# Down projection of the small expert passes: tokens stationary, weights moving, bias as a row

## Chip, cores and metric

The kernel runs on one core of a Trainium2 chip. The metric is the device time of one execution in microseconds (us); less is better. Of runs of a kernel the median is given.

## What is computed

One transformer block on 1024 tokens of width 1024, all in float32: a modulated RMS norm, two kinds of attention, an output projection, and then a mixture of experts: each token goes to 4 of 32 experts, and each expert is a gate/up projection, a clamped SwiGLU and a down projection. The change is in the last part:

```python
def one_block(args):                        # up to 128 tokens of one expert
    tok, wgt, e = args
    xb = t[tok]
    act = clamped_swiglu(xb @ w_gate_up[e] + b_gate_up[e])
    y = act @ w_down[e] + b_down[e]         # (tokens, 1024) @ (1024, 1024)
    return y * wgt[:, None]
...
x = x + gt2 * y                             # gt2: one factor for each of the 1024 columns
return rms_norm(x, g_final)
```

4096 pairs of token and expert are 128 for each expert on average.

## The kernel before

The experts are sorted by how many tokens they have, and each is worked off in one pass of fixed size. `RANK_CAP` holds the sizes: 17 passes of 184 down to 136 tokens (ranks 0 to 16, "wide" here), then 15 of 128 tokens ("narrow"). `NMAIN` = 31 passes are written out, and passes beyond them run in a `Fori` loop on every engine, whose number of turns `n_more` is read from a table; for this input it is one turn, so there are 32 passes, 15 of them narrow.

A pass `i` with `n` tokens goes as follows.

- SyncE (`load_weights`, L1220 to L1228) loads 12 pieces of 256 columns, 1 MB each: 8 of gate/up, 4 of down. Each piece has one slot in SBUF, and the piece of the next pass is issued when TensorE has finished with the slot in this pass. So each piece has most of a pass to arrive. The queue is in order.
- TensorE computes gate and up for `j` = 0 to 7: 16 matmuls each, weights stationary, the transposed tokens `xT` moving (`n` columns). VectorE and ScalarE turn each `j` into a slice of `actT` (L1408 to L1416, L1379): features on the partitions, tokens along the free axis.
- TensorE transposes the tokens of the next pass (`turn_x`, L1290, three groups before the down projection and one inside it). They must have been gathered by then (`s_gx`, L1322).
- The down projection, for `m_` = 0 to 7: 8 matmuls each (L1335), again with a 128x128 block of weights stationary and `actT` moving. Its output has features on the partitions, so bias and `gt2` are one value for each partition, and VectorE applies both in one operation as it copies PSUM into `yT` (L1421).
- To be scattered to token rows, `yT` must be turned back: `turn_y` (L1294, matmul L1301) does half 0 after `m_` = 5 and half 1 after `j` = 0 of the next pass. ScalarE copies each half into `y` and multiplies by the router's weight (`put_y`, L1373).
- GpSimd waits for both halves (`s_ye`, L1247), scatters `y` into `x_acc` with an add, waits until it has landed, loads the list of rows for two passes on (`rows_of`, L1239), and, once that has landed, gathers the tokens of the next pass but one step ahead (`gather`, L1243). This is one chain on one engine: scatter, list, gather; TensorE needs the gather at `turn_x`.

float32 matmuls appear in the profile as two instructions each: the 64 matmuls of a down projection are 128 rows of L1335. Each has its weight load, shown under PEld; PEld rows of a pass follow each other without gaps, so differences of their starts give what each group took.

Of the kernel before, what the change touches and what calls it, by code (L numbers as in the profile page):

```python
# [9 lines left out]
ALU = mybir.AluOpType  # L10
# [132 lines left out]
def hybrid_block(nc, x, c, positions, w_ada, b_ada, g_norm1, w_in, g_q_norm, w_uq, g_kv_norm, w_ukv,  # L143
# [17 lines left out]
    with ExitStack() as ctx:  # L161
# [621 lines left out]
        with nc.Block() as block:  # L783
# [210 lines left out]
            def _(v):  # L994
# [191 lines left out]
        up_t, at = carve(arena, at, CAP)  # L1186
        sig_t, at = carve(arena, at, CAP)
        idx, at = carve(arena, at, 2, 2, 2)
        assert at <= ARENA - kept_free, at
        idx, wgt = idx.bitcast(I32), idx  # L1190

# [2 lines left out]
             "s_gx s_xte s_gu s_gev s_gate s_sigd s_actd s_yt s_yev s_ytr s_ye s_yfree "  # L1194
             "s_sc s_be s_tr s_v3 s_xz s_go").split())
        s_ix = [sem("s_ix0"), sem("s_ix1")]

        def blocks_of(n):

# [15 lines left out]
        with nc.Block() as block:  # L1215
            @block.sync
            def _(sp):
                sp.dma_start(bias_e.rearrange("p a n -> p (a n)"), bias_scr).then_inc(s_be, 16)

                def load_weights(i):  # L1220
                    e = pass_value(sp, i, 0, NE - 1)
                    for q in range(NW):

                        if q < NJ:
                            sp.wait_ge(s_gu, (i - 1) * 8 + JP * q + JP)
                        else:
                            sp.wait_ge(s_yt, (i - 1) * 8 + MP * (q - NJ) + MP)
                        sp.dma_start(w_slot[q], w_piece(e, q)).then_inc(s_wd[q], 16)  # L1228

                for r in range(1, NMAIN):  # L1230
                    load_weights(r)
                with sp.Fori(0, n_more(sp)) as l:
                    load_weights(l + NMAIN)

            @block.gpsimd
            def _(pool):
# [48 lines left out]
            def _(pe):  # L1285
# [19 lines left out]
                def one_pass(i, n, n_before, n_next):  # L1305
                    first = isinstance(i, int) and i == 0
                    for j in range(KD):
# [9 lines left out]
                                m = pe.matmul(bank[j % 4][:, half * 256:half * 256 + n], w_slot[j // JP][:, k, lo:lo + 255:2],  # L1317
                                              xT[:, k, 0:n], start=(k == 0), stop=(k == KD - 1))
                        m.then_inc(s_gu, 1)
                        if j == 0 and n_before:  # L1320
                            turn_y(i - 1, 1, n_before)
                    pe.wait_ge(s_gx, gathered(i + 1))  # L1322
                    for g in range(3):
                        pe.wait_ge(s_gev, i * 8 + g + 5)
                        turn_x(g, n_next)
                    for m_ in range(KD):
                        if m_ % MP == 0:
                            pe.wait_ge(s_wd[NJ + m_ // MP], i * 16 + 16)
# [12 lines left out]
                        if m_ == 5:  # L1341
                            turn_y(i, 0, n)

                pe.wait_ge(s_gx, gathered(0))
                for g in range(4):
                    turn_x(g, RANK_CAP[0])
                for r in range(NMAIN):
                    one_pass(r, RANK_CAP[r], RANK_CAP[r - 1] if r else 0, RANK_CAP[r + 1])
                turn_y(NMAIN - 1, 1, RANK_CAP[NMAIN - 1])
                with pe.Fori(0, n_more(pe)) as l:  # L1350
                    one_pass(l + NMAIN, P, 0, P)
                    turn_y(l + NMAIN, 1, P)

            @block.scalar
            def _(act):
# [10 lines left out]
                def put_y(i, half, par, n, rows_in=0):  # L1366
                    if half == 0:
                        act.wait_ge(s_ix[par], rows_in)
                        if not isinstance(i, int) or i:
                            act.wait_ge(s_yfree, i)  # L1370
                    for b, rows_ in blocks_of(n):
                        act.wait_ge(s_ytr, i * 4 + 2 * half + b + 1)
                        act.activation(y[0:rows_, b, half * 512:(half + 1) * 512], bank[6 + b][0:rows_, :], ACT.Copy,  # L1373
                                       scale=wgt[0:rows_, par, b, 1:2]).then_inc(s_ye, 2 // len(blocks_of(n)))

                def one_pass(i, par, n, n_before, n_next, rows_in):
                    for j in range(KD):
                        act.wait_ge(s_gate, i * 8 + j + 1)
                        act.activation(sig_t[:, 0:n], gate_t[:, 0:n], ACT.Sigmoid, scale=SWISH).then_inc(s_sigd, 1)  # L1379
                        if j == 1 and n_before:  # L1380
                            put_y(i - 1, 1, 1 - par, n_before)
                    take_x(i + 1, range(4), n_next)
                    put_y(i, 0, par, n, rows_in)

                take_x(0, range(4), RANK_CAP[0])
                for r in range(NMAIN):
                    one_pass(r, r % 2, RANK_CAP[r], RANK_CAP[r - 1] if r else 0, RANK_CAP[r + 1], loaded(r))
                put_y(NMAIN - 1, 1, (NMAIN - 1) % 2, RANK_CAP[NMAIN - 1])
                with act.Fori(0, n_more(act)) as l:
                    one_pass(l + NMAIN, HERE, P, 0, P, l * 16 + loaded(NMAIN))  # L1390
                    put_y(l + NMAIN, 1, HERE, P)

            @block.vector
            def _(v):
                PER = 1 + KD
                v.memset(yT, 0.0)
                v.wait_ge(s_be, 16)

                def one_pass(i, n):
                    e = pass_value(v, i, 0, NE - 1)  # L1400
                    link = Chain(v, s_v3, i * PER)
                    if not (isinstance(i, int) and i == 0):
# [2 lines left out]
                    for j in range(KD):  # L1405
# [9 lines left out]
                        v.wait_ge(s_sigd, i * 8 + j + 1)  # L1415
                        v.tensor_tensor(actT[:, j, 0:n], up_t[:, 0:n], sig_t[:, 0:n], ALU.mult).then_inc(s_actd, 1)  # L1416
                        v.wait_ge(s_actd, i * 8 + j + 1)
                    for m_ in range(KD):
                        v.wait_ge(s_yt, i * 8 + m_ + 1)

# [2 lines left out]
                    assert link.done == PER  # L1423

                for r in range(NMAIN):
                    one_pass(r, RANK_CAP[r])
                with v.Fori(0, n_more(v)) as l:
                    one_pass(l + NMAIN, P)


        at = base
# [73 lines left out]
```

## Time and profile before

| | us |
|---|---|
| median of 3 runs | 2730.4 (2725.97 to 2733.56) |
| the profiled execution | 2709.38 |
| its span | 2707.7 |
| PE busy | 2460.5 (91%) |
| PEld busy | 2137.7 (79%) |
| VectorE busy | 973.5 (36%) |
| ScalarE busy | 499.1 (18%) |
| 16 DMA engines, share of the hardware queue | 55.3% |

A busy PE is not PE at its peak; the share is over stages with different limits. The expert passes run from about 978 us to 2667 us of the span, the narrow ones from about 1954 us. GB/s is what the DMA engines moved; the DMA share is how much of the time their packets were in work.

### The profile page before, as it was taken

Reading aid. Unit: us, or ns where it says so; the run is one execution under the profiler, and the core shown is the slowest. Engines: PE = TensorE matmul, PEld = TensorE weight load, DVE = VectorE, ACT = ScalarE, POOL = GpSimd, SP = SyncE. Lnnn points to the kernel's source line nnn. Section 1 sums busy time; section 2 is a strip of 40 time slices with the busy share of each in tenths; the row PEclk is TensorE's granted clock in tenths of the full one; section 3 lists DMA queues with packets and bytes.
Section 4 is the critical chain, followed back from the end, with each engine's and each line's share of the span. In section 5 each row is a group of like instructions: output and inputs, shape, how many; then the busy total and the mean of one; then the engine's idle time right before and its main releaser. Section 6 shows DMA issues by size and latency. Waiting matters only on the chain. (4 is left out here: it accounts for less than half of the span.)

```text
span 2707.7 us, 42501 instructions
## 1 busy us (share of the span) xinstructions
PE 2460.5 (91%) x16554; PEld 2137.7 (79%) x16554; DVE 973.5 (36%) x2849; ACT 499.1 (18%) x1267; POOL 224.5 (8%) x266
## 2 busy tenths in 40 slices
PE   5999998899998359999999999989999999999993
PEld 3555555566666259999999999989999999999993
DVE  2555555666665312222222222222222222222222
ACT  1122123333333011111111111111111111111112
POOL 0000000100000000000110001110010000001011
PEclk8999997899999679999999999999999999999997
DMA  9222223110110277777888777887889999999973
GB/s 333 75 78 72 81 69 129 34 34 34 34 34 24 102 241 226 232 240 243 245 262 245 224 245 239 250 264 222 265 271 290 284 300 287 300 286 292 292 231 140
DMA packets 471824, 524.60 MB, mean 194 GB/s; under 512 B 14110, under 2 KB 441716, under 8 KB 471644
## 3 DMA queue, kind: packets, MB, share of 16 engines
q1 hardware_dynamic: 458540, 484.47, 55.3%
q0 software_dynamic: 13104, 37.64, 6.2%
q8 instruction: 124, 2.03, 0.3%
q14 instruction: 56, 0.46, 0.1%
HBM read 482.89 MB, written 39.17 MB: 193 GB/s over the span
## 5 line engine op out<-in xcount | busy, mean ns | idle before, releaser
L1317 PE MATMUL scores<-arena 128*128 128x128 f32 (+11 forms) x8192 | 1033.5, 288 | 0.5 <-issue 0.5
L1317 PEld LDWEIGHTS scores<-arena 128*128 128x128 f32 x8192 | 1027.6, 196 | 0.8 <-issue 0.8
L1335 PE MATMUL bank<-arena 128*128 128x128 f32 (+11 forms) x4096 | 523.7, 287 | 0.0
L1335 PEld LDWEIGHTS bank<-arena 128*128 128x128 f32 x4096 | 514.4, 194 | 0.0
L1408 DVE TENSOR_SCALAR arena<-scores,arena 128x128 f32<-128x128 f32 (+11 forms) x256 | 93.3, 364 | 710.8 <-PE scores L1317 710.8
L1421 DVE TENSOR_SCALAR arena<-bank,arena 128x128 f32<-128x128 f32 (+11 forms) x256 | 108.5, 424 | 495.6 <-PE bank L1335 495.6
L1379 ACT ACTIVATE arena<-arena 128x128 f32<-128x128 f32 (+11 forms) x256 | 82.2, 321 | 1049.5 <-DVE arena L1408 1049.5
L502 PE MATMUL scores<-arena 128*128 128x512 f32 (+2 forms) x512 | 185.5, 523 | 3.1 <-ACT arena L569 3.1
L1250 POOL DMA_INDIRECT x_acc<-arena x49 | 77.1, 1574 | 1154.6 <-ACT arena L1373 1149.5
L502 PEld LDWEIGHTS scores<-arena 128*128 128x128 f32 x512 | 97.1, 191 | 85.9 <-issue 57.8
L1290 PE MATMUL scores<-arena 128*128 128x128 f32 x400 | 66.4, 312 | 95.9 <-DMA arena<-x_hat,arena 95.6
L1362 ACT ACTIVATE arena<-scores,arena 128x128 f32<-128x128 f32 (+11 forms) x264 | 103.4, 467 | 207.7 <-PE scores L1290 207.0
L959 ACT ACTIVATE arena<-scores,arena 128x128 f32<-128x128 f32 (+7 forms) x128 | 94.8, 740 | 231.9 <-DVE arena L1023 229.9
L1290 PEld LDWEIGHTS scores<-arena 128*128 128x128 f32 x400 | 53.8, 161 | 102.0 <-DMA arena<-x_hat,arena 101.9
L918 PE MATMUL bank<-arena 128*128 128x512 f32 x256 | 116.4, 608 | 2.1 <-issue 1.3
L1373 ACT ACTIVATE arena<-bank,arena 128x512 f32<-128x512 f32 x98 | 62.6, 674 | 247.2 <-PE bank L1301 247.2
L890 PEld LDWEIGHTS bank<-arena 128*128 128x128 f32 x432 | 51.4, 146 | 64.1 <-DVE arena L1033 41.5
L1023 DVE TENSOR_REDUCE arena<-scores 128x1 f32<-128x128 f32 (+7 forms) x128 | 97.0, 758 | 4.5
L918 PEld LDWEIGHTS bank<-arena 128*128 128x128 f32 x256 | 48.3, 194 | 58.9 <-issue 57.3
L890 PE MATMUL bank<-arena 128*128 128x128 f32 x432 | 69.6, 289 | 25.6 <-DVE arena L1033 24.0
L1410 DVE TENSOR_SCALAR arena<-scores,arena 128x128 f32<-128x128 f32 (+11 forms) x256 | 90.9, 355 | 0.0
L1414 DVE SCALAR_TENSOR_TENSOR arena<-arena 128x128 f32<-128x128 f32 (+11 forms) x256 | 78.5, 307 | 27.0 <-DVE arena L1410 0.5
(234 smaller groups left out, 1821.8 us busy)
## 6 DMA issues: line engine op xcount, KB each, us to landing
arena<-in_w_gate_up_dram SPq DMA_DIRECT2D x256, 1024.0 KB, 7.1
arena<-in_w_down_dram SPq DMA_DIRECT2D x128, 1024.0 KB, 5.0
arena<-in_w_ada_dram SPq DMA_DIRECT2D x33, 512.0 KB, 4.0
arena<-in_x_dram SPq DMA_DIRECT2D x17, 512.0 KB, 4.3
arena<-in_w_ada_dram SPq DMA_DIRECT2D x4, 2048.0 KB, 15.9
arena<-in_w_in_dram SPq DMA_DIRECT2D x3, 2048.0 KB, 21.3
x_acc<-arena SPq DMA_DIRECT2D x10, 512.0 KB, 2.9
x_hat<-arena SPq DMA_DIRECT2D x10, 512.0 KB, 2.9
```

Of the source, the lines that this page charges most:

```text
L502: m = pe.matmul(bank[b][:, 0:n], hT[:, k, :], win[:, k, lo:lo + n], start=(k == 0), stop=(k == KD - 1))
L890: m = pe.transpose(b[:, (k - g) * P:(k - g + 1) * P], exps_of(n, k * P, (k + 1) * P), ident)
L918: m = pe.matmul(b[:, :], oT[:, k, :], wout[:, k, h * 512:(h + 1) * 512], start=(k == 0), stop=(k == KD - 1))
L959: act.activation(exps_of(n, 0, kw), scores_of(n, 0, kw), ACT.Exp, bias=nmax[:, n % 8:n % 8 + 1], scale=1.0, accum_out=sums[:, n % 8:n % 8 ...
L1023: v.tensor_reduce(nmax[:, n % 8:n % 8 + 1], scores_of(n, 0, kw), AX_X, ALU.max, negate=True).then_inc(s_max, 1)
L1290: m = pe.transpose(bank[g][:, (2 * kk + b) * P:(2 * kk + b + 1) * P], xg[:, b, (2 * g + kk) * P:(2 * g + kk + 1) * P], ident)
L1317: m = pe.matmul(bank[j % 4][:, half * 256:half * 256 + n], w_slot[j // JP][:, k, lo:lo + 255:2], xT[:, k, 0:n], start=(k == 0), stop=(k == ...
L1335: m = pe.matmul(bank[4 + m_ % 2][:, 0:n], w_slot[NJ + m_ // MP][:, k, lo:lo + P], actT[:, k, 0:n], start=(k == 0), stop=(k == KD - 1))
L1362: m = act.activation(xT[:, k, 0:n], bank[g][:, kk * CAP:kk * CAP + n], ACT.Identity, bias=sh2[:, k:k + 1], scale=a2[:, k:k + 1])
L1408: v.tensor_scalar(gate_t[:, 0:n], b[:, 0:n], bc[:, 0, j:j + 1], LIMIT, ALU.add, ALU.min).then_inc(s_gate, 1)
L1410: v.tensor_scalar(up_t[:, 0:n], b[:, 256:256 + n], bc[:, 1, j:j + 1], 1.0 + LIMIT, ALU.add, ALU.min).then_inc(s_gev, 1)
L1421: v.tensor_scalar(yT[:, m_, 0:n], bank[4 + m_ % 2][:, 0:n], bc[:, 2, m_:m_ + 1], gt2[:, m_:m_ + 1], ALU.add, ALU.mult).then_inc(s_yev, 1)
```

## The change

In passes of at most 128 tokens the roles of the down projection's operands are swapped: for each weight piece `q` and each `k`, `actT[:, k, 0:n]` is stationary and the 256 columns of the piece move. So 32 matmuls of 256 columns replace 64 of 128, and the output has tokens on the partitions; two pieces fill one PSUM bank (banks 4 and 5). VectorE adds the bias and multiplies by the router's weight and by `gt2` in two operations of 512 columns for each half, straight into `y`. `turn_y` and `put_y` are left out for these passes, and so is the wait of each group on the copy of the one before. Since bias and `gt2` now lie along the free axis, they must be in all partitions: the bias row of the expert is loaded for each narrow pass with its 4 KB row repeated to 128 partitions (512 KB in SBUF), and `gt2` is spread once, ahead of the first pass, by eight VectorE operations, two matmuls with `ones` and two copies. The calls behind the last pass and behind the loop's pass for `turn_y` and `put_y` go.

```diff
@@ sync @@
+                def load_bias(i):
+                    e = pass_value(sp, i, 0, NE - 1)
+                    e = bass.ds(e, 1)
+                    sp.wait_ge(s_yev, i * 8)
+                    sp.dma_start(bdb, b_down[0, e].broadcast_to((P, D))).then_inc(s_bd, 16)
+
                 for r in range(1, NMAIN):
                     load_weights(r)
+                    if RANK_CAP[r] <= P:
+                        load_bias(r)
                 with sp.Fori(0, n_more(sp)) as l:
                     load_weights(l + NMAIN)
+                    load_bias(l + NMAIN)
@@ tensor, one_pass @@
-                        if j == 0 and n_before:
+                        if j == 0 and n_before > P:
                             turn_y(i - 1, 1, n_before)
...
+                    if n <= P:
+                        pe.wait_ge(s_yev, i * 8)
+                        for q in range(ND):
+                            pe.wait_ge(s_wd[NJ + q], i * 16 + 16)
+                            for k in range(KD):
+                                if q == 0:
+                                    pe.wait_ge(s_actd, i * 8 + k + 1)
+                                m = pe.matmul(bank[4 + q // 2][0:n, (q % 2) * 256:(q % 2) * 256 + 256], actT[:, k, 0:n],
+                                              w_slot[NJ + q][:, k, :], start=(k == 0), stop=(k == KD - 1))
+                            m.then_inc(s_yt, MP)
+                            if q == 0:
+                                pe.wait_ge(s_gev, i * 8 + 8)
+                                turn_x(3, n_next)
+                        return
@@ tensor, ahead of the passes @@
+                pe.wait_ge(s_gt1, 1 + 2 * KD)
+                for h in range(2):
+                    m = pe.matmul(bank[6 + h][:, :], ones, ysum[:, h, :], start=True, stop=True)
+                m.then_inc(s_gt1T, 1)
+                pe.wait_ge(s_gt1ev, 4)
                 pe.wait_ge(s_gx, gathered(0))
...
-                turn_y(NMAIN - 1, 1, RANK_CAP[NMAIN - 1])
                 with pe.Fori(0, n_more(pe)) as l:
                     one_pass(l + NMAIN, P, 0, P)
-                    turn_y(l + NMAIN, 1, P)
@@ scalar, one_pass @@
-                        if j == 1 and n_before:
+                        if j == 1 and n_before > P:
                             put_y(i - 1, 1, 1 - par, n_before)
                     take_x(i + 1, range(4), n_next)
-                    put_y(i, 0, par, n, rows_in)
+                    if n > P:
+                        put_y(i, 0, par, n, rows_in)
@@ vector @@
+                for k in range(KD):
+                    v.tensor_scalar(ysum[:, k // 4, (k % 4) * P:(k % 4 + 1) * P], ident, gt2[:, k:k + 1], None,
+                                    ALU.mult).then_inc(s_gt1, 1)
+                v.wait_ge(s_gt1T, 2)
+                for h in range(2):
+                    v.tensor_copy(gt2b[:, h * 512:(h + 1) * 512], bank[6 + h][:, :]).then_inc(s_gt1ev, 1)
                 v.memset(yT, 0.0)
+                v.wait_ge(s_gt1ev, 4)
...
+                    if n <= P:
+                        v.wait_ge(s_bd, (i - NWIDE) * 16 + 16 if isinstance(i, int) else biases_in)
+                        v.wait_ge(s_ix[par], rows_in)
+                        v.wait_ge(s_yfree, i)
+                        for h in range(2):
+                            v.wait_ge(s_yt, i * 8 + 4 * h + 4)
+                            v.tensor_tensor(ysum[:, h, :], bank[4 + h][:, :], bdb[:, h * 512:(h + 1) * 512],
+                                            ALU.add).then_inc(s_yev, 4)
+                            v.wait_ge(s_yev, i * 8 + 4 * h + 4)
+                            v.scalar_tensor_tensor(y[:, 0, h * 512:(h + 1) * 512], ysum[:, h, :], wgt[:, par, 0, 1:2],
+                                                   gt2b[:, h * 512:(h + 1) * 512], ALU.mult, ALU.mult).then_inc(s_ye, 2)
+                        assert link.done == PER
+                        return
```

## Rows read from the trace of the kernel before

**Rows 1.** Busy time by stretch: length, busy us of each engine, PEclk, DMA share, GB/s

```profile
2300.00:2400.00 100.00, 99.36 (x855) 98.99 (x855) 28.45 (x90) 14.01 (x38) 6.99 (x7) 1.00 0.94 292
```

**Rows 2.** Timeline, weight loads of one narrow pass: start us, length us, group

```profile
2334.75 3.85 PEld L1317 LDWEIGHTS scores<-arena 128*128 128x128 f32 x32
...
2338.51 0.48 PEld L1301 LDWEIGHTS bank<-arena 128*128 128x128 f32 x4
...
2338.95 26.57 PEld L1317 LDWEIGHTS scores<-arena 128*128 128x128 f32 x224
...
2366.22 0.64 PEld L1290 LDWEIGHTS scores<-arena 128*128 128x128 f32 x6 [0.69 <-DMA arena<-x_hat,arena]
...
2366.82 3.65 PEld L1335 LDWEIGHTS bank<-arena 128*128 128x128 f32 x32
...
2370.39 0.25 PEld L1290 LDWEIGHTS scores<-arena 128*128 128x128 f32 x2
...
2370.61 7.22 PEld L1335 LDWEIGHTS bank<-arena 128*128 128x128 f32 x64
...
2378.20 3.65 PEld L1335 LDWEIGHTS bank<-arena 128*128 128x128 f32 x32
...
2381.77 3.88 PEld L1317 LDWEIGHTS scores<-arena 128*128 128x128 f32 x32
```

**Rows 3.** Timeline, VectorE's first operation of passes 18 and 31

```profile
2006.96 0.18 DVE L1404 TENSOR_SCALAR arena<-arena 128x24 f32 x1 [0.36 <-DVE arena L1421]
...
2618.76 0.18 DVE L1404 TENSOR_SCALAR arena<-arena 128x24 f32 x1 [1.30 <-issue]
```

**Rows 4.** Waits, 2000 to 2600 us: waiting, released by: total us, times, longest

```profile
PEld scores L1290 <- DMA arena<-x_hat,arena: 7.7, 11, 1.7
```

**Rows 5.** Timeline, down projection with 136 moving columns, TensorE

```profile
1890.20 7.60 PE L1335 MATMUL bank<-arena 128*128 128x136 f32 x64
1897.64 1.03 PE L1301 MATMUL bank<-arena 128*128 128x128 f32 x8
```

**Rows 6.** Timeline, single weight loads beside 512 moving columns, 14 in all

```profile
896.97 0.19 PEld L918 LDWEIGHTS bank<-arena 128*128 128x128 f32 x1 [0.24 <-issue]
...
902.55 0.19 PEld L918 LDWEIGHTS bank<-arena 128*128 128x128 f32 x1 [0.24 <-issue]
```

**Rows 7.** Timeline, VectorE on 512 columns from PSUM

```profile
903.67 0.69 DVE L1095 TENSOR_TENSOR arena<-bank,arena 128x512 f32<-128x512 f32 x1 [6.57 <-PE bank L918]
```

**Rows 8.** Timeline, from the last copy of y to the next gather, same pass

```profile
2343.70 0.67 ACT L1373 ACTIVATE arena<-bank,arena 128x512 f32<-128x512 f32 x1
...
2345.18 1.65 POOL L1250 DMA_INDIRECT x_acc<-arena  x1 [31.39 <-ACT arena L1373]
...
2360.44 0.99 POOL L1243 DMA_INDIRECT arena<-x_hat,arena  x1 [6.91 <-issue]
```

**Rows 9.** Timeline, end of pass 30 and entry of the loop

```profile
2617.51 0.42 PEld L1301 LDWEIGHTS bank<-arena 128*128 128x128 f32 x4 [0.70 <-DVE arena L1421]
...
2618.70 30.37 PEld L1317 LDWEIGHTS scores<-arena 128*128 128x128 f32 x256 [0.78 <-issue]
```

**Rows 10.** Timeline, VectorE spreading another factor by the same code, and the experts' first transposes

```profile
409.04 1.65 DVE L1000 TENSOR_SCALAR arena<-arena 128x128 f32<-128x128 f32 x8
...
414.57 1.29 DVE L1003 COPY arena<-bank 128x512 f32<-128x512 f32 x2 [3.87 <-PE bank L858]
...
978.24 3.27 PEld L1290 LDWEIGHTS scores<-arena 128*128 128x128 f32 x16 [45.05 <-DMA arena<-x_hat,arena]
```

**Rows 11.** DMA issues: KB each, median us to landing; and GB/s in 40 slices of 2355:2375

```profile
arena<-in_w_gate_up_dram SPq DMA_DIRECT2D x103, 1024.0 KB, 7.1
...
arena<-in_g_final_dram SPq DMA_DIRECT2D x1, 512.0 KB, 4.5
...
GB/s 385 373 352 313 333 301 342 356 334 297 262 360 373 367 375 371 377 403 336 360 299 307 324 313 254 203 272 375 365 367 373 197 119 121 199 289 387 383 383 334
```

**Rows 12.** Timeline, TensorE waiting for the gather in pass 17

```profile
1988.71 0.88 PE L1290 MATMUL scores<-arena 128*128 128x128 f32 x6 [3.92 <-DMA arena<-x_hat,arena]
```

More of the change, by code:

```diff
@@ L1188, in hybrid_block @@
         idx, at = carve(arena, at, 2, 2, 2)
+        gt2b, at = carve(arena, at, D)
+        bdb, at = carve(arena, at, D)
+        ysum, at = carve(arena, at, 2, 512)
         assert at <= ARENA - kept_free, at
@@ L1196, in hybrid_block @@
         s_ix = [sem("s_ix0"), sem("s_ix1")]
+        s_bd = sem("s_bd")
         def blocks_of(n):
@@ L1368, in put_y @@
                         act.wait_ge(s_ix[par], rows_in)
-                        if not isinstance(i, int) or i:
+                        if i:
                             act.wait_ge(s_yfree, i)
@@ L1387, in _ @@
                     one_pass(r, r % 2, RANK_CAP[r], RANK_CAP[r - 1] if r else 0, RANK_CAP[r + 1], loaded(r))
-                put_y(NMAIN - 1, 1, (NMAIN - 1) % 2, RANK_CAP[NMAIN - 1])
                 with act.Fori(0, n_more(act)) as l:
                     one_pass(l + NMAIN, HERE, P, 0, P, l * 16 + loaded(NMAIN))
-                    put_y(l + NMAIN, 1, HERE, P)
             @block.vector
@@ L1395, in _, with one_pass @@
                 PER = 1 + KD
+                for k in range(KD):
[4 more added lines that the diff above has]
+                    v.tensor_copy(gt2b[:, h * 512:(h + 1) * 512], bank[6 + h][:, :]).then_inc(s_gt1ev, 1)
                 v.memset(yT, 0.0)
+                v.wait_ge(s_gt1ev, 4)
                 v.wait_ge(s_be, 16)
-                def one_pass(i, n):
+                def one_pass(i, n, par, rows_in, biases_in=0):
                     e = pass_value(v, i, 0, NE - 1)
@@ L1425, in _ @@
                 for r in range(NMAIN):
-                    one_pass(r, RANK_CAP[r])
+                    one_pass(r, RANK_CAP[r], r % 2, loaded(r))
                 with v.Fori(0, n_more(v)) as l:
-                    one_pass(l + NMAIN, P)
+                    one_pass(l + NMAIN, P, HERE, l * 16 + loaded(NMAIN), l * 16 + 16 * (NMAIN - NWIDE + 1))
         at = base
```

## The prediction

> **What bounds the kernel now.** I read the busy time by stretch first, to see which engine is full in the stage that the change touches: in a stretch of narrow passes TensorE is busy 99.36 us of 100, at a granted clock of 1.00 (its 2.4 GHz level), VectorE 28.45, ScalarE 14.01, GpSimd 6.99, and the DMA engines' share is 0.94 [rows 1]. So there are two candidates, TensorE and the DMA. The timeline of the weight loads separates them. They stand almost without a gap, so differences of their starts are what each group costs [rows 2]; one pass, from 2334.75 to 2381.77, is 47.02 us:
> - gate/up: 3.76 + 27.27, in which 0.69 us is a wait for the gathered tokens
> - transposes of x: 0.60 + 0.22
> - down: 3.57 + 7.15 + 3.57 = 14.29, or 111.6 ns for each of its 128 instructions (for the 7.15 take 2378.20 - 2370.61 = 7.59 less the 0.44 of a y half)
> - transposes of y: two halves of 0.44, the one beside `j` = 0 seen directly.
> The sum is 47.0. Nothing in it waits for weights: a piece lands 7.1 us after its issue [rows 11], and it is wanted about 47 us after, so some 37 to 40 us are in hand. The waits show the gather as the only DMA that TensorE waits for, 7.7 us in the 600 us that hold the turn of x of passes 18 to 29 [rows 4]. The marks of VectorE at the start of passes 18 and 31 give the mean period: 611.8 us for 13 passes, 47.06 us [rows 3]. So the narrow stage is TensorE's, plus half a microsecond of gather per pass. Whatever leaves TensorE's stream there shortens the kernel by the same amount; whatever leaves ScalarE or VectorE gives nothing by itself.
>
> **The change, part by part.**
>
> *y is no longer turned.* 2 x 0.44 = 0.88 us of TensorE leaves each of 15 passes [rows 2]: 13.2 us. The last of these halves is in the tail, where they and ScalarE's copy are replaced by two VectorE operations of 512 columns; the chain to the last scatter there comes out within half a microsecond of the old one less its 0.44, and I count nothing more.
>
> *32 matmuls of 256 columns for 64 of 128.* The moving columns in all are the same; what can be saved is what each instruction costs beyond its columns. No row has 256. Two widths stand on either side: 64 instructions with 136 columns take 1897.64 - 1890.20 = 7.44 us, 116.25 ns each [rows 5]; with 512 columns weight loads start every (902.55 - 896.97)/13 = 429.2 ns [rows 6]. The line between them is 0.832 ns a column and gives 216.1 ns at 256. The new down projection is 64 x 216.1 = 13.83 us against 14.29, 0.46 less; 15 passes, 6.9 us. The ends: 429.2/2 = 214.6 ns gives 0.56 a pass; two times 111.6 = 223.2 gives none. A weight load takes the 111.6 ns of a slot in today's stream, half of the new slot, and stays hidden. I take 6.9, from 0 to 8.4.
>
> *The waits between groups* (`s_yev`, one group behind) are gone; the tiling shows no gap at them, so nothing. The new `s_yev` wait ahead of the down projection asks for the previous pass's last copy, made 30 us before.
>
> *The gather comes earlier.* Today `y` is complete at 2343.70 + 0.67 = 2344.37, the scatter starts 0.81 later at 2345.18, 10.4 us into the pass, and the gather is issued at 2360.44 [rows 8]; its data reach TensorE at 2366.22, 0.69 too late [rows 2]. After the change `y` is complete once VectorE has done its two operations behind the last group: about 0.2 us of drain, 0.69 for the bias from PSUM [rows 7], and for the second, all in SBUF, I take 0.69 as well. With the 0.81 that is 2.4 us into the next pass, 8.0 earlier, and scatter, list and gather, which follow one another, all move with it. The gather then lands 7 us ahead of its need, even though `turn_x` comes 0.44 earlier. So the wait goes in passes 18 to 31: its 7.7 us [rows 4], of which a little is only the weight side waiting while TensorE still drains; I take 7, between 5 and 7.7. Pass 17 keeps its 3.92 us [rows 12], for its gather stands behind the scatter of wide pass 16, whose `y` is still turned in pass 17.
>
> *The end of pass 30.* The second half of y there stands between the pass and the loop, and its wait of 0.70 for the copy [rows 9] goes with it: 0.7. The 0.78 of loop entry stays.
>
> *VectorE.* Eight copies of y become four operations of 512 columns; behind the pass stand 1.4 us, then the bias columns (0.18), and its first gate copy is due 3.8 us into the pass. Hidden; the cover gone would cost TensorE the excess only. ScalarE loses work that nobody waits for any more.
>
> *The bias row.* One more DMA for each narrow pass, on SyncE behind the pass's 12 pieces, waiting for the previous pass's second bias addition, some 0.9 us into the pass. Behind it in the queue is the first piece of the next pass, which waits for `j` = 0 anyway, 3.8 us in: nobody is held up. VectorE wants it 30 us later; the nearest row, `g_final` spread over 128 partitions by the same kind of DMA, lands in 4.5 us [rows 11]. On the path: 0. What it costs the DMA engines is the third rival.
>
> *Spreading gt2.* The same code spread the attention's factor earlier: from 409.04 to 414.57 + 1.29 = 415.86, 6.8 us [rows 10]. Ahead of the experts it starts at about 966 and ends at about 973; TensorE gets its first tokens at 978.24, after 45.05 us of idleness [rows 10]. Hidden, with 5 us to spare; 0, and not more than 2 should the copies slip.
>
> Sum: 13.2 + 6.9 + 7 + 0.7 = 27.8 us, 1.0%. Against the profiled execution's 2709.4 that is 2681.6. The median of the runs shown is 21 us above that execution, and the trace doesn't say where; should part of it be gather waits in narrow passes, the change takes them too. I subtract from the median: 2730.4 - 27.8 = 2702.6.
>
> **The rivals.**
>
> *A. Only the turn of y counts.* Each 256-column instruction costs as much as two of 128, and the gather, now beside the bias row and earlier weight traffic, is not on time more often than now. For it: no row has 256 columns, and the gather has landed late in most narrow passes. Against it: the line between 136 and 512. 13.2 + 0.7 = 13.9 us: 2716.5.
>
> *B. The runs' extra 21 us are gather waits* in the narrow passes, say half of them. Then the gain is 38: 2692. For it, the wait is the one thing in the stage that depends on memory latency. Against it, wide passes wait for it far more (3.92 and the like), and they keep it.
>
> *C. The DMA becomes the bound.* The share is 0.94 of 47.02, 44.2 us of a pass [rows 1]. With the bias row, which takes a little over 2 us of the engines if half of its 4.5 us landing is transfer, it is 46.4, more than the 45.0 that TensorE then needs (47.02 - 0.69 - 0.88 - 0.46). If the share is real capacity, the period in the end is 46.4. But it is not the bound at once: 1.4 us a pass, 21 us after 15 passes, is less than the 37 us in hand. And the 292 GB/s of this stage are no ceiling: slices go up to 403 [rows 11]; the stage's traffic, 292 GB/s x 47.02 us = 13.7 MB a pass, plus 0.5, over 45.0 us is 316 GB/s. If it did bind from the first pass, the gain would be 15 x 0.6 + 0.7 = 10 us: 2720.
> By the Trainium skill, DMA: Bandwidth & Descriptors, section Specifications, the limit of HBM for one core is about 358 GB/s; an estimate from it is 14.2 MB / 358 GB/s = 40 us a pass, which leaves the DMA unbound. The share in [rows 1] says 46 where this says 40, and slices above 358 stand in [rows 11]; the sum above holds with either.
>
> *D. Slower.* The scatter (which reads and writes `x_acc`), the bias row and the first pieces of the next pass now meet in the first microseconds of a pass. If this stretches the chain from scatter to gather by more than its 7 us of margin, TensorE waits at `turn_x` again, and longer than now. The price is seen in pass 17: 3.92 us [rows 12]. At 14 passes, 14 x 3.92 = 55 less the 20.8 of the first and second part is 34 us slower: 2765. It decides once the chain, 21 us today from scatter to tokens, takes over 28 us, and gives a net loss from 30. Against it: one row more on 14.2 MB.
>
> *E. It does not do what it says*: the stationary load of `actT` is not hidden and a group takes longer than before. A load would have to exceed 216 ns of slot; today it fits 111.6. No change or slightly above: 2728.
>
> **How the numbers follow.** The forecast 0.66 (its own range, with the ends of the parts, 20 to 30 us, and some 4 us of spread of a median: 2697 to 2713); A 0.12; B 0.08; C 0.06; D 0.05; E 0.03. The range reaches over A and B: 2690 to 2718. What a measurement of this kernel can tell from no change is about 0.3%, 8 us: below 2722 is faster. Forecast, A and B are, and most of C: 0.91. Same: E and a part of C, 0.04. Slower: D, 0.05.
>
> **What would show it.** In the new trace: L1301 absent from narrow passes; new down rows of 256 columns whose 32 loads of two pieces span 6.9 us; a pass period of 45.0 us from VectorE's marks; no wait of TensorE for `x_hat` from pass 18 on, the scatter starting 2 to 3 us into the pass; the bias landing in under 10 us; pass 17 still waiting; and the first transposes still at about the same distance behind the gather's list. Wrong would be: a period of 46.2 or more with TensorE stalled on the gather (A, D), waits for weights (C), or wide passes that have changed, for no edit touches them except ahead of pass 0.

## The result, and the profile after

| | before | after |
|---|---|---|
| median, us | 2728.2 (4 runs, 2714.5 to 2733.6) | 2686.7 (4 runs, 2682.9 to 2695.9) |
| ratio | | 0.9851 (95% interval 0.9821 to 0.9882) |
| profiled execution, us | 2709.4 | 2683.3 |
| its span, us | 2707.7 | 2681.7 |
| PE busy, us | 2460.5 | 2444.6 |
| PEld busy, us | 2137.7 | 2094.2 |
| ScalarE busy, us | 499.1 | 479.0 |

The changed kernel is faster by 41.5 us, where 27.8 was forecast, and its median lies 3.3 us under the range. The two profiled executions differ by 26.1 us. So the first question is which of these two numbers is the change. Ratios are of fast runs: two executions of the kernel before, at 3417.8 and 8953.9 us, were slow ones and stand in no ratio.

The same stretch of narrow passes as in [rows 1]; columns are length, busy us of PE, PEld, DVE, ACT and POOL, PEclk, DMA share and GB/s:

```profile
2300.00:2400.00 100.00, 100.00 (x744) 96.48 (x743) 27.96 (x84) 11.38 (x34) 6.93 (x6) 1.00 1.03 320
```

TensorE now has no idle time at all there, at the same granted clock. The DMA share has gone from 0.94 to 1.03, and the rate from 292 to 320 GB/s (rival C of the prediction had estimated 316). One pass of TensorE's matmuls, in place of [rows 2]:

```profile
2309.48 0.82 PE L1303 MATMUL scores<-arena 128*128 128x128 f32 x6
2310.14 3.63 PE L1346 MATMUL bank<-arena 128*128 128x256 f32 x16
2313.61 0.38 PE L1303 MATMUL scores<-arena 128*128 128x128 f32 x2
2313.82 10.54 PE L1346 MATMUL bank<-arena 128*128 128x256 f32 x48
2324.20 0.98 PE L1330 MATMUL scores<-arena 128*128 128x128 f32 x7
```

The down projection is (2313.61 - 2310.14) + (2324.20 - 2313.82) = 3.47 + 10.38 = 13.85 us, 216.4 ns an instruction, where 216.1 was read off the line between 136 and 512 columns. No transposes of y, and the first transpose of x carries no wait. VectorE's marks at the start of passes 18 and 31, in place of [rows 3]:

```profile
2011.21 0.18 DVE L1440 TENSOR_SCALAR arena<-arena 128x24 f32 x1
...
2596.84 0.18 DVE L1440 TENSOR_SCALAR arena<-arena 128x24 f32 x1 [0.97 <-issue]
```

585.6 us for 13 passes, where the kernel before took 611.8. The twelve that are followed by another written-out pass take 44.96 to 45.00 us each; 45.0 was forecast. The last holds the entry of the loop (45.92). TensorE, however, enters the loop without a gap: its matmuls of pass 30 end where those of pass 31 begin, where [rows 9] has waits of 0.70 and 0.78 us and half a turn of y between them.

```profile
2592.74 1.46 PE L1346 MATMUL bank<-arena 128*128 128x256 f32 x6
2594.04 30.42 PE L1330 MATMUL scores<-arena 128*128 128x128 f32 x256
```

GpSimd's chain, in place of [rows 8], now starts 2.9 us into the pass (first gate/up load at 2279.01):

```profile
2280.30 0.75 DVE L1463 SCALAR_TENSOR_TENSOR arena<-arena 128x512 f32<-128x512 f32 x1
...
2281.86 1.64 POOL L1263 DMA_INDIRECT x_acc<-arena  x1 [27.49 <-DVE arena L1463]
...
2292.35 0.77 POOL L1252 DMA_DIRECT2D arena<-table  x1 [8.86 <-issue]
...
2298.64 0.98 POOL L1256 DMA_INDIRECT arena<-x_hat,arena  x1 [5.52 <-DMA arena<-table]
```

The scatter starts half a microsecond later than forecast (2.9 us into the pass for 2.4), and the chain itself has grown. From scatter to gather it takes 14.1 us before and 16.9 after (medians over 12 passes of the two traces). The landing times of the stage show where: the scatter takes 8.7 us to land, where it took 6.4 in the same stretch of before, and the gather 7.2, where it took 6.7. Before:

```profile
x_acc<-arena POOLq DMA_INDIRECT x13, 6.4
...
arena<-x_hat,arena POOLq DMA_INDIRECT x13, 6.7
```

After:

```profile
arena<-in_w_gate_up_dram SPq DMA_DIRECT2D x104, 1024.0 KB, 8.7
...
arena<-in_b_down_dram SPq DMA_DIRECT2D x14, 512.0 KB, 7.0
x_acc<-arena POOLq DMA_INDIRECT x14, 8.7
arena<-x_hat,arena POOLq DMA_INDIRECT x13, 7.2
```

The gather issued at 2298.64 lands by about 2306, and TensorE wants it at 2309.4: some 3.5 us of margin where the forecast had 7. Pass 17 still waits, 3.83 us.

One wide pass has changed too, though no edit touches it. Pass 16 takes 54.4 us from mark to mark where it took 51.3: its wait for the gather is 1.4 us longer, and the 32 loads behind it run at a lowered clock. Before, then after:

```profile
1936.82 0.64 PEld L1290 LDWEIGHTS scores<-arena 128*128 128x128 f32 x6 [3.34 <-DMA arena<-x_hat,arena]
1937.43 3.79 PEld L1335 LDWEIGHTS bank<-arena 128*128 128x128 f32 x32
...
1938.53 0.64 PEld L1303 LDWEIGHTS scores<-arena 128*128 128x128 f32 x6 [4.78 <-DMA arena<-x_hat,arena]
1939.14 5.45 PEld L1362 LDWEIGHTS bank<-arena 128*128 128x128 f32 x32
```

The four traces of the changed kernel, this one and three below, have 53.9 to 54.4 us for it, the three of before 51.3 to 53.0. The new down projection is not the cause: the kernel before with another order on GpSimd in narrow passes alone has 54.2 too. What the cause is stays open.

Ahead of the first pass, in place of [rows 10]: the spreading of `gt2` is over at 971.7, the first transposes follow at 977.6, as before.

```profile
964.56 2.30 DVE L1426 TENSOR_SCALAR arena<-arena 128x128 f32<-128x128 f32 x8 [30.92 <-PEq L783]
...
970.38 1.29 DVE L1430 COPY arena<-bank 128x512 f32<-128x512 f32 x2 [3.53 <-PE bank L1373]
...
977.60 3.65 PE L1303 MATMUL scores<-arena 128*128 128x128 f32 x16 [7.25 <-DMA arena<-x_hat,arena]
```

### The profile page after: what moved, and what is told of

Same layout as the page of the kernel before. It is cut to its first block and busy times, and to the rows that moved or that the text cites. A ratio compares the mean times of both kernels' runs of the same rounds, so it can differ in the third digit from the quotient of the medians.

```text
span 2681.7 us, 40329 instructions
## 1 busy us (share of the span) xinstructions
PE 2444.6 (91%) x15478; PEld 2094.2 (78%) x15478; DVE 971.0 (36%) x2799; ACT 479.0 (18%) x1237; POOL 224.4 (8%) x266
## 5 line engine op out<-in xcount | busy, mean ns | idle before, releaser
L1362 PE MATMUL bank<-arena 128*128 128x136 f32 (+10 forms) x2176 | 302.3, 299 | 0.0
L1362 PEld LDWEIGHTS bank<-arena 128*128 128x128 f32 x2176 | 296.8, 196 | 0.0
L1346 PE MATMUL bank<-arena 128*128 128x256 f32 x960 | 214.5, 381 | 0.0
L1346 PEld LDWEIGHTS bank<-arena 128*128 128x128 f32 x960 | 181.0, 191 | 24.7
L1470 DVE TENSOR_SCALAR arena<-bank,arena 128x136 f32<-128x136 f32 (+10 forms) x136 | 59.3, 436 | 314.6 <-PE bank L1362 314.6
L1303 PE MATMUL scores<-arena 128*128 128x128 f32 x400 | 66.4, 313 | 54.0 <-DMA arena<-x_hat,arena 53.9
L890 PEld LDWEIGHTS bank<-arena 128*128 128x128 f32 x432 | 51.8, 147 | 64.3 <-DVE arena L1033 41.7
L918 PEld LDWEIGHTS bank<-arena 128*128 128x128 f32 x256 | 48.6, 195 | 59.3 <-issue 57.7
## 6 DMA issues: line engine op xcount, KB each, us to landing
arena<-in_w_in_dram SPq DMA_DIRECT2D x3, 2048.0 KB, 21.8
```

Of the source, the lines that this page charges most:

```text
L890: m = pe.transpose(b[:, (k - g) * P:(k - g + 1) * P], exps_of(n, k * P, (k + 1) * P), ident)
L918: m = pe.matmul(b[:, :], oT[:, k, :], wout[:, k, h * 512:(h + 1) * 512], start=(k == 0), stop=(k == KD - 1))
L1303: m = pe.transpose(bank[g][:, (2 * kk + b) * P:(2 * kk + b + 1) * P], xg[:, b, (2 * g + kk) * P:(2 * g + kk + 1) * P], ident)
L1346: m = pe.matmul(bank[4 + q // 2][0:n, (q % 2) * 256:(q % 2) * 256 + 256], actT[:, k, 0:n], w_slot[NJ + q][:, k, :], start=(k == 0), stop=( ...
L1362: m = pe.matmul(bank[4 + m_ % 2][:, 0:n], w_slot[NJ + m_ // MP][:, k, lo:lo + P], actT[:, k, 0:n], start=(k == 0), stop=(k == KD - 1))
```

## Experiments

### Repeats, and the parts of TensorE's work

The two kernels once more, unchanged.

> The kernel before, unchanged, for a second profile. Theory 1 (the profiled execution of before was a quick one, and usual executions wait longer for the gather in narrow passes): ratio 1.00 to the kernel before, and a profile whose span is above 2707.7 us with more gather wait in passes 18 to 31 than the first profile's 7.7 us, or, if it is as quick as the first, about the same wait. Theory 2 (the usual executions are slower in the wide passes or ahead of them, where the change does nothing): the marks of passes 18 and 31 lie 611.8 us apart as before, within 2 us, whatever the span.

Measured: 2726.8 us, ratio 1.0001 (0.9975 to 1.0028). The profiled execution was 2713.8 us; its marks:

```profile
2008.30 0.18 DVE L1404 TENSOR_SCALAR arena<-arena 128x24 f32 x1 [0.35 <-DVE arena L1421]
...
2623.19 0.18 DVE L1404 TENSOR_SCALAR arena<-arena 128x24 f32 x1 [1.31 <-issue]
```

614.9 us for the 13 passes, 3.1 more than in the first trace, in a span 4.4 us longer. By the letter that is theory 1's side, with theory 2's 2 us missed by 1.1. But this execution too was one of the quickest, 13 us under the median, so what a usual one loses is not yet told.

> The changed kernel, unchanged, for a ratio with its interval on the chip of the other runs. Theory 1: ratio 0.985 (0.982 to 0.988), since the narrow passes keep a period of 45.0 us in every execution. Theory 2: ratio 0.990, the 26 us between the two first profiles, and the earlier larger ratio was scatter of wide passes. Both: period 44.97 us from pass 18 on, no gather wait there.

Measured: 2694.0 us, ratio 0.9884 (0.9856 to 0.9911), that is 33.7 us of difference in the medians; period 44.97 us again. Between the two theories' numbers.

Then the 256 columns by themselves:

```diff
-                            for k in range(KD):
...
-                                m = pe.matmul(bank[4 + q // 2][0:n, (q % 2) * 256:(q % 2) * 256 + 256], actT[:, k, 0:n],
-                                              w_slot[NJ + q][:, k, :], start=(k == 0), stop=(k == KD - 1))
+                            for hf in range(2):
+                              for k in range(KD):
...
+                                m = pe.matmul(bank[4 + q // 2][0:n, (q % 2) * 256 + hf * P:(q % 2) * 256 + hf * P + P], actT[:, k, 0:n],
+                                              w_slot[NJ + q][:, k, hf * P:hf * P + P], start=(k == 0), stop=(k == KD - 1))
```

> The changed kernel, tokens stationary, but each weight piece moves as two times 128 columns, so 128 instructions again in place of 64. If the price of an instruction beyond its columns is what the 256 columns saved: 111.6 ns each, down projection 14.3 us instead of 13.8, period 45.4 to 45.5 us, 7 us over 15 passes: ratio 0.0025 above the changed kernel's. If the 256-column instruction has no part in the gain: period 44.97 unchanged.

Measured: 2700.3 us, ratio 0.9902 (0.9863 to 0.9941). Two neighbouring marks of its trace:

```profile
2205.74 0.18 DVE L1441 TENSOR_SCALAR arena<-arena 128x24 f32 x1
2251.16 0.18 DVE L1441 TENSOR_SCALAR arena<-arena 128x24 f32 x1
```

The period is 45.42 to 45.45 us, so 256 columns for twice 128 are worth 0.46 us a pass, as forecast. Its down loads span (2238.26 - 2234.69) + (2249.20 - 2238.48) = 14.29 us, the 111.6 ns each of [rows 2]:

```profile
2234.69 3.65 PEld L1347 LDWEIGHTS bank<-arena 128*128 128x128 f32 x32
2238.26 0.25 PEld L1303 LDWEIGHTS scores<-arena 128*128 128x128 f32 x2
2238.48 10.80 PEld L1347 LDWEIGHTS bank<-arena 128*128 128x128 f32 x96
2249.20 2.91 PEld L1330 LDWEIGHTS scores<-arena 128*128 128x128 f32 x24
```

So at 128 columns it makes no difference to the price which operand is stationary. The gate/up matmuls, of 128 columns too, cost more, 118.5 ns each by [rows 2], (3.76 + 26.58) / 256; their weights are read with a stride of 2, which no run varied.

And the turns of y, put back as transposes that wait for nobody:

```diff
+                def spare_turn(b):
+                    for k in range(4):
+                        pe.transpose(bank[b][:, k * P:(k + 1) * P], ident, ident)
...
+                        elif j == 0 and n_before:
+                            spare_turn(7)
...
+                            if q == 2 and not (isinstance(i, int) and i == NWIDE):
+                                spare_turn(6)
```

> The changed kernel with the two half turns of y put back as 2 x 4 transposes of the identity that nobody reads (bank 7 behind slice 0, bank 6 behind the third weight piece; in the loop's pass only the second). If a half is worth 0.44 us of TensorE's stream: period 44.97 + 0.88 = 45.85 us, 12 us in all, ratio 0.0045 above the changed kernel's. If they were worth more for another reason (waits for the copy of y): period under 45.85 here, since these wait for nobody.

Measured: 2703.2 us, ratio 0.994 (0.992 to 0.9961); period 45.84 to 45.87, 0.88 above the changed kernel's. The changed kernel on the same chip, a third time:

> The changed kernel, unchanged, beside the run with early gather in narrow passes. Ratio to before 0.985 to 0.988 by the two measurements so far; period 44.97 us.

Measured: 2689.8 us, ratio 0.9889 (0.9857 to 0.9921). The spare turns cost 13.4 us in the medians, 0.0051 in the ratio, with 12 expected.

### The gather chain

The scatter released as late as before the change:

```diff
                     pool.wait_ge(s_ye, i * 4 + 4)
+                    if isinstance(i, int) and n <= P:
+                        pool.wait_ge(s_actd, (i + 1) * 8 + 2)
                     pool.sem_inc(s_go, 1)
```

> The changed kernel, but GpSimd holds the scatter of each narrow pass until VectorE has finished gate/up slice 1 of the next pass, which is about when it was released before the change (10.4 us into the pass). If the earlier chain is what took the gather wait away: the chain of 21 us ends at 31.4 us into the pass, the transposes are due at 30.3, so the period is 46.0 to 46.3 us and 14 passes lose 14 to 18 us: ratio 0.991 to 0.993. If the wait went for another reason (no turn of y beside the copies): period 45.0, ratio as the changed kernel's.

Measured: 2736.0 us, ratio 1.0043 (1.0023 to 1.0063): slower than the kernel before, with all of TensorE's savings still in it. The direction was as expected; the loss against the changed kernel beside it, 42 us in the medians, is two to three times the 14 to 18 expected. From 2029 to 2660 us TensorE waits for the gather in every pass, 27.7 us in all:

```profile
PEld scores L1305 <- DMA arena<-x_hat,arena: 27.7, 13, 4.9
```

and the longer of these waits bring the clock down with them. This is a pass of 52.19 us, its mean granted clock 0.93, and in it the 16 loads behind a wait of 4.71 us, which take 5.27 us where they take 3.34 at full clock:

```profile
2121.05:2173.24 52.19, 47.67 (x330) 45.23 (x329) 12.61 (x38) 5.49 (x16) 3.39 (x3) 0.93 0.88 272
```

```profile
2154.16 1.14 PEld L1305 LDWEIGHTS scores<-arena 128*128 128x128 f32 x6 [4.71 <-DMA arena<-x_hat,arena]
2155.28 5.27 PEld L1348 LDWEIGHTS bank<-arena 128*128 128x128 f32 x16
```

Three causes add up: TensorE reaches `turn_x` 0.4 us earlier in the pass, the chain is longer (16.0 us from scatter to gather in this trace, 14.1 in the first of before), and the clock. Passes 18 to 30 take 623.9 us, 38.3 more than in the changed kernel, of which 27.7 are waits. The early release is thus a condition of the whole gain.

What stretched the chain:

```diff
-                    if RANK_CAP[r] <= P:
+                    if r == NWIDE:
                         load_bias(r)
...
                     load_weights(l + NMAIN)
-                    load_bias(l + NMAIN)
...
-                        v.wait_ge(s_bd, (i - NWIDE) * 16 + 16 if isinstance(i, int) else biases_in)
+                        v.wait_ge(s_bd, 16)
```

> The changed kernel, but the bias row is loaded for the first narrow pass only and the later narrow passes add that same row (their bias is the wrong expert's). If the bias loads cost nothing but a longer gather chain inside its margin: period 44.97, ratio equal to the changed kernel's 0.988, and from scatter to gather 15.3 us instead of 16.8. If the DMA engines were a bound: period below 44.9.

Measured: 2691.5 us, ratio 0.9891 (0.9858 to 0.9924), the changed kernel's within the intervals; period 44.96 to 44.98. From scatter to gather the median over 12 passes is 14.2 us, as before the change, and the scatter lands in 6.5 us:

```profile
x_acc<-arena POOLq DMA_INDIRECT x13, 6.5
```

So the bias row, issued one microsecond ahead of the scatter, is what lengthens the chain by 2.7 us, and it costs no time otherwise.

Then the gather taken out of the chain: three list buffers, and the gather issued ahead of the scatter of the pass before. For the kernel before:

```diff
-        idx, at = carve(arena, at, 2, 2, 2)
+        idx, at = carve(arena, at, 3, 2, 2)
...
-                    gather((r + 1) % 2, RANK_CAP[r + 1])
-                    scatter(r, r % 2, RANK_CAP[r])
-                    rows_of(r + 2, r % 2)
+                    gather((r + 1) % 3, RANK_CAP[r + 1])
+                    if r:
+                        scatter(r - 1, (r - 1) % 3, RANK_CAP[r - 1])
+                    rows_of(r + 2, (r + 2) % 3)
+                scatter(NMAIN - 1, (NMAIN - 1) % 3, RANK_CAP[NMAIN - 1])
```

> The kernel before, but with three buffers for the lists of rows in place of two, so that GpSimd gathers the next tokens ahead of the scatter of the pass before, not behind it. TensorE should never wait for a gather. Narrow period 46.3 to 46.4 us (47.02 less the 0.69 of wait). If gather waits and the clock they cost are all that varies between runs of the kernel before, the runs of this one lie within 0.2% of each other. Ratio to before: the first trace's idle ahead of the transposes sums to 50 us behind the first pass, plus 10 to 15 us of lowered clock: 0.975 to 0.98.

Measured: 2635.3 us, ratio 0.9687 (0.9659 to 0.9714), more than expected; its six runs lie within 0.5% of each other, not 0.2%. Behind the first pass TensorE doesn't wait for a gather. The narrow period is 46.36 to 46.38 us in most passes; passes 18 and 31 start at

```profile
1940.24 0.18 DVE L1406 TENSOR_SCALAR arena<-arena 128x24 f32 x1 [0.35 <-DVE arena L1423]
...
2543.95 0.18 DVE L1406 TENSOR_SCALAR arena<-arena 128x24 f32 x1 [1.30 <-issue]
```

603.7 us apart. This is the kernel before's narrow stage without waits, so the waits were 611.8 - 603.7 = 8.1 us in its first trace and 614.9 - 603.7 = 11.2 in the second.

The same edit on the changed kernel:

> The changed kernel with the same three list buffers (g_final's load shares a semaphore of the setup, as there are no more). Narrow period 44.97 us as in the changed kernel. Against the kernel before with early gather only TensorE's work differs: if the gain is 13.2 (turn of y) + 6.9 (256 columns) + 0.7, it is 21 us, 0.008, faster than that one: ratio 0.967 to 0.972. If the change had some further gain, the difference of these two is as large as the 34 to 41 us that the change brought without early gather.

Measured: 2612.7 us (2612.2 to 2616.6), ratio 0.9597 (0.9573 to 0.9621). Marks 585.6 us apart:

```profile
1940.47 0.18 DVE L1442 TENSOR_SCALAR arena<-arena 128x24 f32 x1
...
2526.06 0.18 DVE L1442 TENSOR_SCALAR arena<-arena 128x24 f32 x1 [0.96 <-issue]
```

With the waits gone from both, the change is worth 2635.3 - 2612.7 = 22.6 us in the medians and 2632.9 - 2611.1 = 21.8 in the spans of the two traces; 21 were expected from TensorE's work alone. This version is faster than both kernels.

### Where the rest of the difference stands

> The kernel before, unchanged, for a third profile. Its two profiles so far are among its quickest executions (2709 and 2714 us against a median of 2728). Theory 1: if this execution is near 2728 us, the 15 us more stand in the narrow passes, as longer gather waits with a lowered clock behind them (marks of passes 18 and 31 over 620 us apart). Theory 2: they stand in the wide passes or ahead, and the marks are 612 to 615 us apart.

Measured: one execution of 2710.7 us, again a quick one, so the condition of theory 1 was not met. Its marks:

```profile
2004.65 0.18 DVE L1404 TENSOR_SCALAR arena<-arena 128x24 f32 x1 [0.35 <-DVE arena L1421]
...
2620.35 0.18 DVE L1404 TENSOR_SCALAR arena<-arena 128x24 f32 x1 [1.30 <-issue]
```

615.7 us: 12.0 of waits, the most of the three traces, in an execution 3 us quicker than the second, which had 11.2. So the time of an execution does not follow from the waits of its narrow passes.

The traces of the changed kernel, two of which are usual executions (2692.7 us, and 2692.8 in the fourth measurement below), say where it does come from. Their marks of passes 18 and 31 are all 585.6 us apart, while passes 0 to 16 take 982.4, 986.0, 986.9 and 991.4 us. The second's 9.4 us above the first stand in wide passes (3.6) and ahead of them (6.8); the fourth's 9.5 in wide passes (9.0).

Next, the kernel before with the early gather in narrow passes alone (the edit is against the one with early gather everywhere):

```diff
-                    if r:
+                    if r < NWIDE:
+                        scatter(r, r % 3, RANK_CAP[r])
+                    elif r > NWIDE:
                         scatter(r - 1, (r - 1) % 3, RANK_CAP[r - 1])
```

> The kernel before with early gather (three list buffers) in the narrow passes alone; wide passes keep the old order, and pass 17 its wait. It differs from the kernel before only in the gather waits of passes 18 to 31, and from the changed kernel only in TensorE's own work. Theory 1 (usual executions of before lose some 20 us to gather waits and the clock behind them in narrow passes): 2705 to 2710 us, ratio 0.992 to 0.9935, and the changed kernel is 20 to 23 us faster than this one. Theory 2 (the waits there are the 7 us of the traces in every execution): 2720 us, ratio 0.9975, and the changed kernel's distance to it is over 30 us.

Measured: 2716.2 us, ratio 0.9971 (0.9951 to 0.9992). That is 0.0029, 8 us (2 to 13), of gather waits in narrow passes: theory 2. Its marks lie 603.7 us apart, the narrow stage without waits once more:

```profile
2016.80 0.18 DVE L1408 TENSOR_SCALAR arena<-arena 128x24 f32 x1 [0.35 <-DVE arena L1425]
...
2620.48 0.18 DVE L1408 TENSOR_SCALAR arena<-arena 128x24 f32 x1 [1.30 <-issue]
```

The changed kernel beside it was 26.4 us faster in the medians, 0.0082 in the ratios (22 us). Theory 2 had asked for over 30 here, so its second condition failed; 22 to 26 us is what the change brings without the gather waits.

Last, 13 narrow passes left out of each kernel, so that the stage is timed without a trace:

```diff
-NMAIN = NE - 1
+NMAIN = 18
...
-                link(v.tensor_scalar(ptab[:, 2:3], ends[:, NE - 1:NE], -float(NMAIN), None, ALU.add))
+                link(v.tensor_scalar(ptab[:, 2:3], ends[:, NE - 1:NE], -float(NE - 1), None, ALU.add))
```

> The kernel before with 19 passes in place of 32: the 13 narrow passes of ranks 18 to 30 of one size are left out (their experts' tokens get no output of them), so the loop's pass follows pass 17. Its distance to the kernel before is 13 narrow passes in usual, untraced executions. Traces give 611.8 to 615.7 us for them. Theory 1 (usual executions wait longer in narrow passes): distance 622 to 630 us, time 2098 to 2104. Theory 2 (the rest is in wide passes): distance 612 to 617, time 2109 to 2113, ratio 0.774.

Measured: 2114.0 us beside 2728.3 for the whole kernel, ratio 0.7756 (0.773 to 0.7782). Distance 614.2 us; by the interval of the ratio, 605 to 619, which leaves out the 622 to 630 of theory 1.

> The changed kernel with the same 13 narrow passes left out. Both theories: its distance to the changed kernel is 13 x 44.97 = 584.6 us, 2 more at most, as nothing waits there. Against the kernel before with 13 left out the change should bring only what passes 17 and the last one hold: 2.8 to 6 us.

Measured: 2109.0 us, ratio 0.773 (0.7706 to 0.7754); the changed kernel beside it:

> The changed kernel, unchanged, on the chip of the two short ones, so that the distances are taken on one chip. Ratio 0.9875 to 0.989 by the mean of the measurements so far; period 44.97 us.

Measured: 2694.0 us, ratio 0.9871 (0.9842 to 0.99). Distance 585.0 us, against 584.6 expected.

So 13 narrow passes take 614.2 us before and 585.0 after in usual executions, as in the traces. Most of the 13 to 19 us by which usual executions of before exceed its traced ones is thus not in the narrow passes. 29.2 us of the gain are in these 13 passes, and 5.0 in what is left (the medians of the two short kernels, whose intervals overlap).

## Why the prediction was right or wrong

**The bound.** Right. TensorE's stream set the stage's time, and what was taken from it came off: 46.37 us a pass without waits before, 44.97 after.

**y no longer turned.** Right: 0.88 us a pass forecast, 0.88 by the spare turns.

**256 columns.** Right: 0.46 forecast, 0.46 by the kernel with 128. The two make 1.34 of the 1.40 us between 46.37 and 44.97; the other 0.06 no run assigns. The three parts that are TensorE's own were to give 20.8 us; the two kernels with early gather differ by 22.6, and their traces by 21.8.

**The end of pass 30.** Forecast 0.7, with the 0.78 of loop entry staying. It did not stay: TensorE goes from pass 30 to pass 31 without a gap, which gives the 0.78 as well.

**The gather: the step that failed.** The mechanism was right, the wait is gone in every trace of the changed kernel, and the late release shows that the early one did it. Its size is the term that was mis-sized. I took 7 us, between 5 and 7.7, from the waits of one trace, a window that ended ahead of the last two passes. The marks minus the stage without waits give 8.1 for that same trace, and 11.2 and 12.0 for the two others; the untraced distance gives 614.2 - 603.7 = 10.5, and the run with early gather in narrow passes 8 (2 to 13). I had put the lower end below the one row I had and no upper end above it, though a wait for memory is what differs from execution to execution. With 10.5 in place of 7 the sum is 31.3, and with TensorE's part as measured, 22.6 for 20.8, it is 33.1. The low end of my range for the sum was wrong too: the ends of the parts add up to 13.2 + 0 + 5 + 0.7 = 18.9, not 20.

**The margin.** Forecast 7 us, found about 3.5: the bias row lengthened the scatter by 2.3 us and the chain by 2.7, the scatter started 0.5 later than forecast, and the gather took 0.5 longer to land. I had costed the row at nothing on the path, rightly, but had not taken it off the margin, although my rival D named just this meeting. D's chance was fair and its direction real: the late release, which removes the margin, is slower than before.

**The median and the range.** The changed kernel, unchanged, came to 2686.7, 2694.0, 2689.8 and 2694.0 us, ratios 0.9851, 0.9884, 0.9889 and 0.9871, whose mean is 0.9874: about 34 us. The forecast is 0.9898, inside the intervals of the second to the fourth and outside the first's. The first median lay 15.9 us under the forecast's 2702.6. Of these, 2.2 are the starting point (2730.4, the median of three runs; 2728.2 with the fourth), up to 3.5 the gather and 1.8 TensorE's part. The largest piece, 7.1 us, is that the first measurement gave 41.5 where the mean of the four ratios gives 34.4, and 1.3 are left, which no run assigns. So the second step that failed is the 4 us allowed for the spread of a median: four medians of one kernel differ by 7.3. The low end of 2690 was reached over rival B at 2692 with next to nothing beyond.

**Rival B** put half of the 21 us between the profiled execution and the median into gather waits of narrow passes. The distances of the short kernels and the run with early gather in narrow passes (8 us, not 17) speak against it. Its number, 2692, is nearest to the four medians all the same; that is luck, for its cause gives at most 3.5 of its 10.5 us. Where the usual executions of before lose the rest stays open, outside the narrow passes: no trace caught such an execution. With all gather waits taken out the changed kernel's six runs lie within 0.17%, though those of before still lie within 0.5% only; in the changed kernel the usual executions lose in wide passes and ahead of them; and before's untraced runs list a mean granted clock of 0.954 or 0.955 up to 2714 us and 0.945 to 0.952 above 2726. So the wide passes' waits and their clock are the likely place, which for the kernel before is argued, not shown.

**Rival A** fell with the period of 44.97, **E** with the 216.4 ns. **C**, the DMA as the bound, fell most plainly: a share of 1.03 with nothing waiting for a weight. By the Trainium skill, Perfetto Trace Analysis, section Identifying the Most-Contended Engine, the occupancy of the 16 DMA engines misleads, and bandwidth is to be read instead; by that, the trace agrees: the share passed 1 while the period stayed TensorE's, and taking away the bias row changed the share from 1.03 to 0.99 and the period by nothing.

## What to carry to other kernels

When an operand's role is swapped so that the result comes out in the layout of its consumer, count what the old layout cost behind it, the turn back and the later release of everything chained to it, before counting the matmuls. A wait for memory that one trace shows as small needs an upper end well above that row, and a new transfer belongs in the margin of the chain that it meets, even where it costs nothing itself. And where two traces show the same chain ending a little late, ask whether it need be a chain: one more list buffer was worth more here (0.9687 by itself, where the change by itself gives 0.987, and 0.9597 for both) than the change itself.

## What the runs showed of the hardware

- A float32 matmul instruction here costs 0.832 ns a column and about 3 ns: 116.25 ns at 136 columns, 216.4 at 256, 429.2 at 512. At 128 it costs 111.6 ns, 2 more than that line, whichever operand is stationary, and 118.5 in gate/up, where the stationary weights have a stride of 2 elements.
- A wait of TensorE can cost more than itself, and its length alone doesn't say whether it will. The wait of 4.71 us shown above was followed by loads at a lowered clock. One of 2.85 us in the third trace of before was not (a pass of 49.37 us at a clock of 1.00), while behind one of 2.57 us in a wide pass of the changed kernel 12 transposes took 2.82 us, where they take 1.53 elsewhere.
- A 4 KB row repeated to all partitions (512 KB in SBUF) lands in 7.0 us among other traffic, and delays a scatter issued a microsecond behind it by 2.3 us.
